# Spreading projection pieces over both halves of a mixer chunk, and building one FFN panel later from its stored parts

**Profiler page.** One profiled execution on the slowest core, in us unless ns is written; L12 is line 12 of the kernel. 1 busy time (PEld: TensorE's weight loads), 2 busy tenths in 40 slices (PEclk: granted clock), 3 DMA queues, 4 the chain that ended last, 5 costly groups with the idle time before them and its releaser, 6 DMA issues.

```text
span 2736.4 us, 51065 instructions
## 1 busy us (share of the span) xinstructions
PE 2683.6 (98%) x18801; PEld 2634.3 (96%) x18801; DVE 1984.7 (73%) x2490; ACT 866.1 (32%) x1380; POOL 1255.1 (46%) x732
## 2 busy tenths in 40 slices
PE   9999999999999999999999999999999999999997
PEld 8999999989999999999999999999899999999997
DVE  7648897478976676667846598875788766677778
ACT  4333231124422232223423342312343322232233
POOL 2333333212665666666433333232126666666663
PEclk9999999999999999999999999999999999999998
DMA  4324343320211111111223243244111111111112
GB/s 166 129 78 151 121 128 131 104 79 32 63 54 46 46 46 46 58 49 47 68 90 106 92 153 134 97 141 133 41 40 55 46 46 55 52 46 46 55 55 90
DMA packets 74103, 220.12 MB, mean 80 GB/s; under 512 B 18480, under 2 KB 19632, under 8 KB 72896
## 3 DMA queue, kind: packets, MB, share of 16 engines
q1 hardware_dynamic: 69584, 202.80, 22.7%
q10 hardware_dynamic: 4368, 15.33, 1.9%
HBM read 176.87 MB, written 41.73 MB: 80 GB/s over the span
## 4 chain that ended last, share of the span: by engine, by line
PE 59%; issue 17%; POOL 11%; DVE 9%; DMA 2%; ACT 1%; PEld 1%; POOLq 0%; DVEq 0%; SPq 0%; ACTq 0%
PE ps L909 17%; PE ps L911 17%; PE ps L910 17%; POOL sb_w_lo L812 7%; DVE sb_pt L1947 2%; DMA sb_w_raw<-w 1%; DVE sb_x L1937 1%; POOL sb_w_raw L855 1%; POOL sb_wsum L844 1%; POOL sb_w_raw L851 1%; PE ps L1043 1%; DVE sb_fpt L2534 1%; PE ps L1157 1%; PE ps L1067 1%; PE ps L1078 1%
## 5 line engine op out<-in xcount | busy, mean ns | idle before, releaser
L812 POOL TENSOR_TENSOR sb_w_lo<-sb_w_raw,sb_w_hi 128x512 fp32r<-128x512 f32 (+1 forms) x348 | 639.6, 1843 | 428.1 <-ACT sb_w_hi L1735 420.3
L909 PE MATMUL ps<-sb_p_hi,sb_w_hi 128*128 128x258 f32 (+1 forms) x2528 | 727.8, 288 | 4.0 <-POOL sb_w_lo L812 3.4
L911 PE MATMUL ps<-sb_p_hi,sb_w_lo 128*128 128x258 f32 (+1 forms) x2528 | 725.0, 287 | 0.0
L910 PE MATMUL ps<-sb_p_lo,sb_w_hi 128*128 128x258 f32 (+1 forms) x2528 | 724.5, 287 | 0.0
L809 POOL TENSOR_TENSOR sb_w_hi<-sb_w_raw,sb_ones 128x1024 fp32r<-128x1024 f32 (+1 forms) x92 | 179.5, 1951 | 866.4 <-PEq L906 766.0
L909 PE MATMUL ps<-sb_h_hi,sb_w_hi 128*128 128x344 f32 x1632 | 533.4, 327 | 4.7 <-DVE sb_h_lo L1899 2.4
L910 PE MATMUL ps<-sb_h_lo,sb_w_hi 128*128 128x344 f32 x1632 | 522.0, 320 | 0.0
L911 PE MATMUL ps<-sb_h_hi,sb_w_lo 128*128 128x344 f32 x1632 | 520.7, 319 | 0.0
L909 PEld LDWEIGHTS ps<-sb_p_hi,sb_w_hi 128*128 128x128 f32 x2528 | 476.8, 189 | 5.9 <-POOL sb_w_lo L812 4.8
L910 PEld LDWEIGHTS ps<-sb_p_lo,sb_w_hi 128*128 128x128 f32 x2528 | 478.2, 189 | 0.0
L911 PEld LDWEIGHTS ps<-sb_p_hi,sb_w_lo 128*128 128x128 f32 x2528 | 477.2, 189 | 0.0
(11 more groups left out here) (336 smaller groups left out, 3687.5 us busy)
## 6 DMA issues: line engine op xcount, KB each, us to landing
sb_w_raw<-w SPq DMA_DIRECT2D x178, 512.0 KB, 3.9
proj<-sb_ev SPq DMA_DIRECT2D x56, 516.0 KB, 3.0
sb_rawx<-w SPq DMA_DIRECT2D x44, 512.0 KB, 3.5
sb_pt<-proj SPq DMA_DIRECT2D x20, 516.0 KB, 5.1
sb_raw<-proj SPq DMA_DIRECT2D x16, 516.0 KB, 4.5
sb_raw<-proj ACTq DMA_DIRECT2D x16, 516.0 KB, 4.2
sb_ch<-cumT SPq DMA_DIRECT2D x32, 256.0 KB, 3.9
sb_raw<-ssd_state SPq DMA_DIRECT2D x4, 1024.0 KB, 6.3
```

Of the source, the lines that this page charges most:

```text
L812: return nc.gpsimd.tensor_tensor(o, a, h.bitcast(F32), ALU.subtract)
L909: mm(o, wh, ah, start=first, stop=False)
L910: mm(o, wh, al, start=False, stop=False)
L911: return mm(o, wl, ah, start=False, stop=last)
```

**Old kernel.**

| what | value |
| --- | --- |
| time, median of 3 runs | 2740.18 us (2738.57 to 2741.34) |
| the profiled execution's own time | 2738.57 us |
| its span | 2736.4 us |
| TensorE matmuls busy | 2683.6 us (98%) |
| VectorE busy | 1984.7 us (73%) |
| ScalarE busy | 866.1 us (32%) |
| GpSimd busy | 1255.1 us (46%) |

**Computes.**

```python
for l in range(DEPTH):
    h = _rmsnorm(x, w['norm_mix_g'][l])
    proj = jnp.einsum('bld,de->ble', h, w['w_in'][l])
    # three head groups read slices of proj: RG-LRU, retention, Mamba-2 SSD
...
    x = x + jnp.einsum('blm,md->bld', mix, w['w_out'][l])
    h = _rmsnorm(x, w['norm_ffn_g'][l])
    gu = jnp.einsum('bld,df->blf', h, w['ffn_w_up'][l])
    gate, up = gu[..., :D_FF], gu[..., D_FF:]
    gate, ffn_buf = _causal_dwconv(gate, st_ffn_conv[l], w['ffn_conv_w'][l], w['ffn_conv_b'][l])
    x = x + jnp.einsum('blf,fd->bld', jax.nn.gelu(gate) * up, w['ffn_w_down'][l])
```

**Patch.**

```diff
-def chunks(each):
-    return [(f"{x}{c}", share) for c in range(NCH) for x, share in (("a", 2.0 * each), ("b", 0.0))]
+def chunks(share):
+    return [(f"{x}{c}", share) for c in range(NCH) for x in "ab"]
...
-    with nc.sbuf_tensor("sb_panel4", [P, 4, H], F32) as panel4:
-        pass
...
-    fourths = [panel4[:, k, :] for k in range(4)]
+    fourths = (fpt[:, 0, 0:H], fpt[:, 1, 0:H])
...
             def hi_t(panel, kk, t):
                 act.wait_ge(*sg.after("pn_t", (panel, kk)))
-                if panel == I4:
-                    act.wait_ge(*seen("f_done", layer, None, 7))
...
             y_part(0, y_hi, -2, 0)
             hi(0, 1)
-            for kk in range(4):
-                hi_t(I4, kk, fourths[kk])
             gelu("first", 1)
             hi(0, 2)
             copy_p1(0, 0)
             hi(0, 3)
             hi(0, 4)
+            hi_t(I4, 0, fourths[0])
+            hi_t(I4, 1, fourths[1])
+            hi_t(I4, 2, fourths[0])
+            hi_t(I4, 3, fourths[1])
             y_part(0, y_hi, -2, 1)
...
                 stt(tb, x[:, 4 + kk, n1], gp(4 + kk), ta, ALU.mult, ALU.subtract).then_inc(*sg.on("pn_t", (I6, kk)))
-                dve.wait_ge(*sg.after("pn_t", (I6, kk)))
-                stt(fourths[kk], x[:, 4 + kk, n0], gp(4 + kk), tb, ALU.mult, ALU.subtract).then_inc(*sg.on("pn_t", (I4, kk)))
...
+            def fourth(kk):
+                t = fourths[kk % 2]
+                dve.wait_ge(*(sg.after("pn_lo", (I4, kk - 2)) if kk > 1 else sg.after("pn_lo", (I7, 3))))
+                stt(t, x[:, 4 + kk, n0], gp(4 + kk), p_hi[:, I6, kk, :].bitcast(F32), ALU.mult,
+                    ALU.subtract).then_inc(*line.step())
+                dve.wait_ge(*line.last())
+                v.tensor_tensor(t, t, p_lo[:, I6, kk, :].bitcast(F32), ALU.subtract).then_inc(*sg.on("pn_t", (I4, kk)))
...
             conv_gate(0, "first", 1)
-            lo_t(I4, 0, fourths[0])
+            y_rest(0, -2, y_hi, y_lo, 0).then_inc(sg.sem("f_split"), 1)
             scale_gelu("first", 1)
             dve.wait_ge(*line.last())
             plain_up(1)
-            for kk in range(1, 4):
-                lo_t(I4, kk, fourths[kk])
-            dve.wait_ge(*sg.after("pn_lo", (I4, 3)))
-            y_rest(0, -2, y_hi, y_lo, 0).then_inc(sg.sem("f_split"), 1)
+            piece_done(None, 7)
+            fourth(0)
+            fourth(1)
+            lo_t(I4, 0, fourths[0])
             dve.wait_ge(*seen("f_split", layer, 0, -1))
             c11(0, 0)
+            fourth(2)
+            lo_t(I4, 1, fourths[1])
+            fourth(3)
+            lo_t(I4, 2, fourths[0])
+            lo_t(I4, 3, fourths[1])
             y_rest(0, -2, y_hi, y_lo, 1).then_inc(sg.sem("f_split"), 1)
```

**Predicted.** TensorE, busy for 98% of the span, was taken as the limit. 4.4 us (first retention unit) + 1.5 (second) - 0.5 (early FFN part) made about 5.5 us, so 2746 us, range 2739 to 2752.

**After the run.** The kernel now needs 0.67% more time.

The changed kernel takes 2760.58 us (median of 4 runs, 2758.55 to 2763.48) against 2740.76 us before: a ratio of 1.0067, 95% interval 1.0055 to 1.008. It is 19.8 us slower, where 5.5 us were forecast. The profiled execution took 2761.91 us, its span is 2759.8 us.

The account below looks back on a forecast made before the run.

Parts of the forecast that it names:

- What bounds the kernel: Whole kernel: TensorE is the limit, busy for 98% of the span, so only changes to its waits count.
- the late building of the fourth panel: First FFN block: the panel's eight rebuilt VectorE steps and late ScalarE copies fit in slack, at no cost.
- over 40 us: First FFN block: slack from the last plain tile to the seventh product, at some 6.9 us a product.
- VectorE's eight steps: First FFN block: rebuilding the fourth panel takes eight VectorE steps, under 1 us each, which fit in the slack.
- The gain at the start of the FFN: Early FFN part: without the fourth panel, waits for rstd (0.8 us) and up tile (0.3 us) shrink; 0.5 us in all.
- The retention units: Fewer projection pieces ahead of A steps leave TensorE waiting for state updates: 4.4 us first unit, 1 to 2 us second.
- four A parts left without cover: First retention unit: rounding leaves two chunks without pieces ahead of A; 1.1 us bare, four times, 4.4 us.
- the second unit: Second retention unit: one piece left ahead of A, waits of 0.1 to 0.2 us, twelve chunks over both layers, 1 to 2 us.
- The Mamba units: Two Mamba units: short pieces still lie between one B and the next, only split in halves; counted as nothing.
- The rival, that spread evictions end VectorE's late answers: Nearly full Mamba chunks: VectorE answers sooner, bare waits vanish and long output waits end; about 2736 us, chance of faster 0.10.

**Why the prediction was wrong: the slack was worked out from the wrong duration, and ScalarE's list was not followed.**

**What bounds the kernel: right.** TensorE is busy for 98% of the span before and after, and what was lost was lost in waits of TensorE and in the clock behind them.

**The main cause, which the prediction had at zero cost.** The prediction let the late building of the fourth panel, one of the seven operand sums of the FFN's up products, fit into slack. It is the larger part of the 19.8 us: with the late panel alone the kernel took 2754.1 us against 2740.5 (13.7 us more), of which 12.1 us lie at the panel when the two traces are lined up matmul by matmul. In the first FFN block of each layer ScalarE's list has the panel's four copies, each waiting for VectorE, ahead of the copy of the weights for the sixth product. That copy moved from 713.4 us to 724.3 us, TensorE stood for 5.46 us, and it then ran at half clock, 0.64 us for three matmuls where 0.36 us is usual. That ScalarE's order makes this wait is shown: with only that copy moved ahead of the last two panel copies the sixth product started without a wait, the first blocks lost 5.9 and 5.7 us in place of 8.5 each, and the kernel took 2746.3 us. A wait of 3.55 us was left one product later. It ends on the next weights, behind the same copies; how much of it their order could return was read from the trace and not run.

**The step that failed.** The prediction gave the panel "over 40 us" after the last plain tile (the plain tiles are the products just ahead of this block), from "some 6.9 us a product, 24 matmuls of 288 ns". But 288 ns is how long one matmul is in flight, and they overlap. A group of three starts 0.36 us after the one before, so 24 matmuls take 8 x 0.36 = 2.9 us. The seventh product, which reads the panel, comes 6 x 2.9 = 17 us after the first, not 41. The page of the Trainium skill "TensorE: Matmul & The Clock Gate", section "Wait — 56ns, not 53.3ns?", has the start-to-start time of back-to-back matmuls at full clock as columns over 2.4 GHz plus about 2.5 ns; by that 258 columns make an estimate of 110 ns. The trace has 0.36/3 = 0.12 us, a tenth more, and far from 288 ns.

**And the slack that was left was used up.** VectorE began the panel only at 712.9 us, 6.2 us after the first product, and ended it at 724.2, just when the seventh product was due. With the weights of the sixth product copied earlier, the panel ended 0.9 us after TensorE was free for the seventh. The prediction had VectorE's eight steps at "under 1 us each": beside GpSimd's splits three of them took 1.06, 1.66 and 1.78 us, against 0.69 to 0.76 for the same steps later.

**The step that was left out.** The first thing to be late was not the panel but what stood behind it in ScalarE's list. The weights of the sixth product may be copied once the third product is done, and TensorE wants them two products later, 5.8 us by the true pace. Slack had to be counted for everything behind the moved work on its engine, and the prediction counted it only for the panel.

**The gain at the start of the FFN: right in direction, too small.** The prediction took 0.5 us for both layers; lined up matmul by matmul, it was about 2.4 us in each layer. In the first layer three waits vanished: 0.8 us for the sums behind rstd, 0.8 us for split weights and 0.3 us for the up tile. The prediction named the first and the third, 2.2 us over both layers, put their gain at 0.5 in all, and missed the second.

**The retention units: right, in the cause and nearly in the size.** Each step through a 128-token chunk there has an A part on TensorE that waits for VectorE's state update, and the projection pieces ahead of it are its cover. Forecast were 4.4 us for four A parts left without cover in the first of a layer's two retention units and about 1.5 us for the second unit. With the new shares alone (2749.1 us), the matmuls of the first unit fell back by 2.1 us in each layer and those of the second by 0.9 us, 6.0 us together. The Mamba units were put at nothing, and cost nothing (a delay of 0.2 us at their end).

**The rival, that spread evictions end VectorE's late answers: it did not happen.** TensorE's waits for VectorE's additions to x were 5.3 us before and 5.4 us after.

**The sum that follows.** 6.0 for the shares, -2.4 x 2 for the start of the FFN, and 8.6 and 8.7 for the first blocks is 18.5 us, of 23.4 us between the two profiled spans and 19.8 us between the medians. The rest is about 1.5 us in each layer's retention units, where the changed kernel's profile has one more stretch at half clock than the one before, and 1.6 us late in the kernel, which was not followed up. What sets off those stretches stays open: they come in kernels with the old and the new shares alike (four in the profile with the old shares and the late panel, three with the new shares alone), and filling the two uncovered waits with matmuls left them (2751.9 us against 2749.1 without the filling).

**What to carry to other kernels.**

Take the pace of overlapping matmuls from the starts of neighbours in the timeline, never from the mean duration of a group: the two differed by a factor of 2.4 here, and with it every slack. When work is moved later on an in-order engine, write down what stands behind it in that engine's list and when each of those is wanted; here the first to be late were the weights behind the panel's copies, ahead of the panel itself. If moved work must wait for another engine, put the copies that feed the bounding engine ahead of it; one such copy was worth 5.4 us here. And line up two profiles before reading a difference of medians as the price of one edit: 7.9 us between two kernels held 5.4 us of the edit, and stretches at half clock elsewhere.

**What the runs showed of the hardware.**

After a long wait of TensorE its clock was at half. After the waits of 5.5 us the granted clock was 0.50 (1.2 GHz in place of 2.4) in 726 to 730 us and 0.66 in 730 to 734, in the changed kernel, and 0.57 in 722 to 726 with the panel alone; after the wait of 3.55 us it was 0.76 in 722 to 726. That a stand of TensorE lets its clock fall to half is also what the Trainium skill states in "TensorE: Matmul & The Clock Gate", section "What's actually happening". In the changed kernel this cost about 2.5 us beside the wait of 5.5. It was not always an extra price: with the panel alone the half clock ended sooner, and TensorE lost the time in waits for weights; the block lost about 8.5 us in both.

The clock also fell to half without such a wait: in all six profiles there are stretches in the retention units, at about 1.5 us each, and no wait of TensorE in these units was longer than 1.9 us.

The steps of VectorE that read two operands from SBUF were slower beside GpSimd: the same subtraction of 128x516 took 1.66 us at 713.99, while GpSimd's splits ran until 716.8, and 0.69 us at 717.39, after them. The Trainium skill, "SBUF — State Buffer", section "Who interferes with whom", says that a DVE instruction with two SBUF inputs contends with a GpSimd instruction that reads SBUF; the trace agrees.
